# First norm of a two-block transformer kernel: odd tiles turned in idle PSUM banks, gain row spread by a 97-row product, rests made in the order of the values product

**Profile.** One profiled execution on the slowest core, in us unless ns is written; L12 is line 12 of the kernel. 1 busy time (PEld: TensorE's weight loads), 2 busy tenths in 40 slices (PEclk: granted clock), 3 DMA queues, 4 the chain that ended last, 5 costly groups with the idle time before them and its releaser, 6 DMA issues.

```text
span 1212.6 us, 16119 instructions
## 1 busy us (share of the span) xinstructions
PE 1189.5 (98%) x6066; PEld 988.9 (82%) x6066; DVE 734.9 (61%) x1116; ACT 618.6 (51%) x1043; POOL 150.3 (12%) x233
## 2 busy tenths in 40 slices
PE   8999999999999999999999999999999999999997
PEld 6788788678888888888788798888898888888885
DVE  5556567754333465775277676355647758559478
ACT  5556586666333245632566454343456355454463
POOL 3023224320000011000033100010001010000011
PEclk8999999999999999999999999999999999999999
DMA  5422233214433425342112345222286463653732
GB/s 181 104 68 53 53 105 105 52 36 111 115 87 104 166 78 176 88 140 70 52 54 105 124 137 174 87 72 68 87 242 141 138 153 91 211 119 85 210 70 87
DMA packets 151738, 133.33 MB, mean 110 GB/s; under 512 B 5297, under 2 KB 124145, under 8 KB 151666
## 3 DMA queue, kind: packets, MB, share of 16 engines
q1 hardware_dynamic: 144688, 113.39, 31.2%
q0 software_dynamic: 3456, 12.58, 5.5%
q10 hardware_dynamic: 3522, 6.39, 1.6%
HBM read 115.55 MB, written 4.22 MB: 99 GB/s over the span
## 4 chain that ended last, share of the span: by engine, by line
PE 89%; DVE 6%; ACT 3%; issue 1%; DMA 1%; SPq 0%; POOL 0%; POOLq 0%; ACTq 0%; DVEq 0%
PE lin L928 23%; PE lin L930 23%; PE lin L929 23%; PE tr L1107 2%; PE sc L930 2%; PE sc L929 2%; PE sc L928 2%; PE tr L1100 1%; DVE w_lo L2252 1%; PE sc L1117 1%; PE tr L928 1%; PE tr L929 1%; PE tr L930 1%; PE sc L1119 1%; DVE neg_max L2277 1%
## 5 line engine op out<-in xcount | busy, mean ns | idle before, releaser
L928 PE MATMUL lin<-h_hi,w_hi 128*128 128x512 f32 (+1 forms) x824 | 317.2, 385 | 0.4 <-DVE v_hl L2333 0.4
L930 PE MATMUL lin<-h_hi,w_lo 128*128 128x512 f32 (+1 forms) x824 | 309.5, 376 | 0.0
L929 PE MATMUL lin<-h_lo,w_hi 128*128 128x512 f32 (+1 forms) x824 | 309.1, 375 | 0.0
L2252 DVE TENSOR_TENSOR w_lo<-w_raw,w_hi 128x1024 fp32r<-128x1024 f32 x160 | 195.7, 1226 | 150.8 <-ACT w_hi L1542 149.9
L1542 ACT ACTIVATE w_hi<-w_raw 128x1024 fp32r<-128x1024 f32 x162 | 170.7, 1056 | 141.6 <-PE lin L930 53.8
L930 PEld LDWEIGHTS lin<-h_hi,w_lo 128*128 128x128 f32 x824 | 155.1, 188 | 28.4
L928 PEld LDWEIGHTS lin<-h_hi,w_hi 128*128 128x128 f32 x824 | 155.3, 189 | 27.8 <-issue 0.6
L929 PEld LDWEIGHTS lin<-h_lo,w_hi 128*128 128x128 f32 x824 | 155.5, 189 | 24.8 <-issue 0.2
L2277 DVE TENSOR_REDUCE neg_max<-sc 128x1 f32<-128x128 f32 (+3 forms) x112 | 52.4, 478 | 72.9 <-PE sc L1119 52.7
L2252 DVE TENSOR_TENSOR u_lo<-u_raw,u_hi 128x256 fp32r<-128x256 f32 (+2 forms) x48 | 37.3, 777 | 71.0 <-ACT u_hi L2151 38.5
L1584 ACT ACTIVATE p<-sc,neg_max 128x128 f32<-128x128 f32 (+1 forms) x80 | 42.2, 527 | 69.7 <-DVE neg_max L2277 69.3
(11 more groups left out here) (363 smaller groups left out, 2315.2 us busy)
## 6 DMA issues: line engine op xcount, KB each, us to landing
w_raw<-in_w_in SPq DMA_DIRECT2D x74, 512.0 KB, 3.9
w_raw<-in_w_up SPq DMA_DIRECT2D x32, 512.0 KB, 4.3
wd_b<-in_w_down SPq DMA_DIRECT2D x24, 512.0 KB, 5.2
w_raw<-in_w_out SPq DMA_DIRECT2D x16, 512.0 KB, 3.6
w_raw<-in_w_xkv SPq DMA_DIRECT2D x16, 512.0 KB, 3.9
x_m<-in_x SPq DMA_DIRECT2D x8, 512.0 KB, 6.0
w_raw<-in_w_branch SPq DMA_DIRECT2D x8, 512.0 KB, 4.0
w_raw<-in_w_xq SPq DMA_DIRECT2D x8, 512.0 KB, 3.8
```

The costliest lines, as they stand in the source:

```text
L928: pe.matmul(o, lh, rh, start=start, stop=False)
L929: pe.matmul(o, lh, rl, start=False, stop=False)
L930: return pe.matmul(o, ll, rh, start=False, stop=stop)
L2252: return dve.tensor_tensor(out, x, as_f32(hi), ALU.subtract)
```

**Starting point.**

- median of 3 runs: 1217.49 us (1216.93 to 1217.54)
- the profiled execution's own time: 1214.45 us
- its span: 1212.6 us
- PE busy (share of the span): 1189.5 us (98%)
- PEld (weight load) busy: 988.9 us (82%)
- DVE busy: 734.9 us (61%)
- ACT busy: 618.6 us (51%)
- POOL busy: 150.3 us (12%)
- chain that ended last: PE 89%, DVE 6%, ACT 3%, issue 1%, DMA 1%

**Reference program.**

```python
def rms_norm(x, g, eps):
    xf = x.astype(jnp.float32)
    y = xf * lax.rsqrt(jnp.mean(xf * xf, axis=-1, keepdims=True) + eps)
    return (y * g.astype(jnp.float32)).astype(x.dtype)

h = rms_norm(x, g_pre[l], NORM_EPS)            # (1, 512, 1024)
proj = jnp.einsum('bsd,dn->bsn', h, w_in[l])   # w_in: (1024, 6152)
qa, ka, va, fa, za, qb, kb, vb, zb, gates = jnp.split(proj, SPLIT_POINTS, axis=-1)
...                                            # two attentions, gates, a second block with
...                                            # two more attentions and an MLP of 4096
```

**Modification.**

- The gain row is loaded into partition 96 of its buffer instead of partition 0; VectorE sets partitions 0 to 95 to zero, and the spreading product takes 97 rows instead of one.
- In the first norm, tile 1 is turned into the banks `lin` 2 and 3 and tile 3 into the two banks `sc`; tiles 0 and 2 stay in `tr`. Of the waits ahead of turning only that of tile 2 for the rests of tile 0 remains.
- VectorE makes the rests of the turned halves in the order tile 0 half 0, tile 1 half 0, tile 0 half 1, tile 1 half 1, then tiles 2 and 3. Tile 0 is scaled in two halves, the first ahead of the variance of tile 1; the variances, scalings and rests of the later tiles are interleaved.
- The values product is made of blocks (tile, q) of six matmuls. A block begins when the rounded parts are there; its two matmuls with the rest of the weights and its two with the rest of h wait for these alone. The block (2, 0) stands between the turning of tiles 2 and 3.

```diff
--- before.py
+++ after.py
@@ -456,6 +456,7 @@
         w_hi_s = sem("w_hi_s")
         w_lo_s = sem("w_lo_s")
         ones_made = sem("ones_made")
+        gain_rows = sem("gain_rows")
         gain_spread = sem("gain_spread")
         lin_step = sem("lin_step")
         act_evac = sem("act_evac")
@@ -601,6 +602,18 @@
 
             return sum_bank(h)[:, 0:NT * HD].rearrange("p (t n c) -> p t n c", t=NT, c=LEVELS[lev])
 
+
+        norm1_rests = [(0, 0), (1, 0), (0, 1), (1, 1), (2, 0), (2, 1), (3, 0), (3, 1)]
+
+        def norm1_lo(*parts):
+
+            return max(norm1_rests.index(part) for part in parts) + 1
+
+        def turned_bank(r):
+
+            t, half = divmod(r - R0["norm1"], 2)
+            return {1: lin[:, 2 + half, :], 3: sc[:, half, :]}.get(t, tr[:, r % 2, :])
+
         def column(name):
             return a[name].rearrange("l d -> d l")
 
@@ -1093,11 +1106,13 @@
                 pe.wait_ge(h_ready, H0[name] + t + 1)
                 for half in range(2):
                     r = R0[name] + 2 * t + half
-                    if r >= 2:
+                    if name != "norm1":
                         pe.wait_ge(tr_lo, r - 1)
+                    elif t == 2:
+                        pe.wait_ge(tr_lo, norm1_lo((0, half)))
                     for b in range(4):
                         c = P * (4 * half + b)
-                        mm = pe.transpose(tr[:, r % 2, P * b:P * b + P], src[:, c:c + P], ident[:, :])
+                        mm = pe.transpose(turned_bank(r)[:, P * b:P * b + P], src[:, c:c + P], ident[:, :])
                     mm.then_inc(tr_done, 1)
 
             def turn_probs(r, src, n):
@@ -1188,8 +1203,9 @@
             for n in range(WARM):
                 pe.matmul(lin[:, 3, 0:P], ones[:, :], ones[:, :], start=True, stop=True)
             pe.wait_ge(gain_in[0], 16)
+            pe.wait_ge(gain_rows, 1)
             for j in range(2):
-                mm = pe.matmul(sc[:, j, :], ones[0:1, :], B["gain"][0:1, 0, T * j:T * j + T], start=True, stop=True)
+                mm = pe.matmul(sc[:, j, :], ones[0:97, :], B["gain"][0:97, 0, T * j:T * j + T], start=True, stop=True)
             mm.then_inc(gain_spread, 1)
             pe.wait_ge(consts_made, 1)
             hh, hl = B["h_hi"], B["h_lo"]
@@ -1198,30 +1214,55 @@
             for t in range(2):
                 turn_tile("norm1", t, B["x_m"][:, t, :])
 
-            def value_rows(pair, q):
+            def value_block(t, q, lo_last=True):
 
                 u, g = U["va"][q], G["va"][0]
-                split_done(pe, u)
                 wh, wl = slots(u, 2)
-                for t in (2 * pair, 2 * pair + 1):
-                    if q == 0:
-                        claim(g + t)
-                        pe.wait_ge(tr_lo, R0["norm1"] + 2 * t + 2)
+                o, c = bank(g + t), slice(P * t, P * t + P)
+                if q == 0:
+                    claim(g + t)
+                    if t >= 2:
+                        pe.wait_ge(tr_lo, norm1_lo((1, 0), (1, 1)))
+                pe.wait_ge(w_hi_s, u + 1)
+                pe.wait_ge(tr_hi, R0["norm1"] + 2 * t + q // 2 + 1)
+                for k in range(2):
+                    pe.matmul(o, hh[:, 2 * q + k, c], wh[:, k, :], start=(q == 0 and k == 0), stop=False)
+
+                def by_rest_of_w(last):
+                    split_done(pe, u)
                     for k in range(2):
-                        f, c = 2 * q + k, slice(P * t, P * t + P)
-                        mm = three(bank(g + t), hh[:, f, c], hl[:, f, c], wh[:, k, :], wl[:, k, :], f == 0, f == 7)
-                    if q == 3 or t == 3:
-                        mm.then_inc(lin_step, 1)
-
-            value_rows(0, 0)
-            value_rows(0, 1)
-            for t in range(2, 4):
-                turn_tile("norm1", t, B["x_m"][:, t, :])
-            value_rows(1, 0)
-            value_rows(1, 1)
+                        mm = pe.matmul(o, hh[:, 2 * q + k, c], wl[:, k, :], start=False, stop=(last and q == 3 and k == 1))
+                    return mm
+
+                def by_rest_of_h(last):
+                    pe.wait_ge(tr_lo, norm1_lo((t, q // 2)))
+                    for k in range(2):
+                        mm = pe.matmul(o, hl[:, 2 * q + k, c], wh[:, k, :], start=False, stop=(last and q == 3 and k == 1))
+                    return mm
+
+                if lo_last:
+                    by_rest_of_w(False)
+                    mm = by_rest_of_h(True)
+                else:
+                    by_rest_of_h(False)
+                    mm = by_rest_of_w(True)
+                if q == 3 or t == 3:
+                    mm.then_inc(lin_step, 1)
+
+            for t in range(2):
+                value_block(t, 0)
+            for t in range(2):
+                value_block(t, 1, lo_last=False)
+            turn_tile("norm1", 2, B["x_m"][:, 2, :])
+            value_block(2, 0)
+            turn_tile("norm1", 3, B["x_m"][:, 3, :])
+            value_block(2, 1)
+            for q in range(2):
+                value_block(3, q)
             for pair in range(2):
                 for q in range(2, 4):
-                    value_rows(pair, q)
+                    for t in (2 * pair, 2 * pair + 1):
+                        value_block(t, q)
             few_features("fa", hh, hl, (0, 1))
             for name in ("qa", "ka"):
                 t_groups(name, 0, 2, hh, hl)
@@ -1561,7 +1602,7 @@
 
             def turned_hi(r, out):
                 act.wait_ge(tr_done, r + 1)
-                act.activation(out, tr[:, r % 2, :].rearrange("p (b c) -> p b c", b=4), ACT.Copy).then_inc(tr_hi, 1)
+                act.activation(out, turned_bank(r).rearrange("p (b c) -> p b c", b=4), ACT.Copy).then_inc(tr_hi, 1)
 
             def turned_tile_hi(name, t, buf):
                 for half in range(2):
@@ -1652,7 +1693,7 @@
                     out = values_of(name)[:, t, :].rearrange("p (h s d) -> p h s d", h=8, s=2)[:, :, 0, :]
                     act.activation(out, bank(g).rearrange("p (h d) -> p h d", h=8), ACT.Copy).then_inc(act_evac, 1)
 
-            load(B["gain"][0:1, 0, :], a["g_pre"][0:1, :] if len(a["g_pre"].shape) == 2 else
+            load(B["gain"][96:97, 0, :], a["g_pre"][0:1, :] if len(a["g_pre"].shape) == 2 else
                  a["g_pre"].rearrange("(o d) -> o d", o=1), gain_in[0])
             act.wait_ge(ones_made, 1)
 
@@ -2239,13 +2280,16 @@
                 n = N0[name] + t
                 dve.scalar_tensor_tensor(out, x, rstd[:, n:n + 1], gain, ALU.mult, ALU.mult).then_inc(h_ready, 1)
 
+            def turned_half_lo(name, t, half, hi, lo):
+                r = R0[name] + 2 * t + half
+                k, c = slice(4 * half, 4 * half + 4), slice(P * t, P * t + P)
+                dve.wait_ge(tr_hi, r + 1)
+                dve.tensor_tensor(lo[:, k, c], turned_bank(r).rearrange("p (b c) -> p b c", b=4),
+                                  as_f32(hi[:, k, c]), ALU.subtract).then_inc(tr_lo, 1)
+
             def turned_tile_lo(name, t, hi, lo):
                 for half in range(2):
-                    r = R0[name] + 2 * t + half
-                    k, c = slice(4 * half, 4 * half + 4), slice(P * t, P * t + P)
-                    dve.wait_ge(tr_hi, r + 1)
-                    dve.tensor_tensor(lo[:, k, c], tr[:, r % 2, :].rearrange("p (b c) -> p b c", b=4),
-                                      as_f32(hi[:, k, c]), ALU.subtract).then_inc(tr_lo, 1)
+                    turned_half_lo(name, t, half, hi, lo)
 
             def lo_part(out, x, hi, scale=1.0):
                 if scale == 1.0:
@@ -2346,31 +2390,48 @@
                 lo_part(lo, src, hi).then_inc(y_lo_s, 1)
 
 
+            dve.memset(B["gain"][0:96, 0, :], 0.0).then_inc(gain_rows, 1)
             dve.wait_ge(consts_made, 1)
             def x_variance(t):
                 dve.wait_ge(sq_done, Q0["norm1"] + t + 1)
                 variance(N0["norm1"] + t)
 
-            def x_norm(t):
-                if t == 0:
-                    dve.wait_ge(gain_spread, 1)
-                normed("norm1", t, B["x_m"][:, t, :], B["x_m"][:, t, :], sc[:, :, :].rearrange("p a b -> p (a b)"), NT)
-
-            for t in range(2):
-                x_variance(t)
-            for t in range(2):
-                x_norm(t)
+            def x_norm(t, halves=(0, 1)):
+
+                dve.wait_ge(rstd_done, N0["norm1"] + t + 1)
+                c = slice(T * halves[0], T * halves[-1] + T)
+                ins = dve.scalar_tensor_tensor(B["x_m"][:, t, c], B["x_m"][:, t, c], rstd[:, t:t + 1],
+                                               sc[:, :, :].rearrange("p a b -> p (a b)")[:, c], ALU.mult, ALU.mult)
+                if halves[-1] == 1:
+                    ins.then_inc(h_ready, 1)
+
+            def h_rest(n):
+
+                turned_half_lo("norm1", *norm1_rests[n], B["h_hi"], B["h_lo"])
+
+            assert N0["norm1"] == 0
+            x_variance(0)
+            dve.wait_ge(gain_spread, 1)
+            x_norm(0, (0,))
+            x_variance(1)
```

(25 more changed lines are left out.)

**Estimate beforehand.** The prediction took TensorE's start to bound the kernel. Its terms, 2.7 (waits) + 0.3 (tile 0) + 0.6 (clock) less about 0.2 for waits partly hidden, gave 3.4 us, so 1214.1 us, range 1211.6 to 1216.2.

**Outcome.** Change in run time: -0.49%.

With the change the kernel took 1210.51 us (median of 4 runs, 1209.3 to 1211.6) against 1217.21 us before (4 runs, 1216.24 to 1217.54): a ratio of 0.9951, with a 95% interval of 0.9938 to 0.9964. Measured again beside the experiments, it was 1209.89 us against 1217.28 us, ratio 0.9942 (0.9929 to 0.9955). Faster, as forecast, but by 6.7 us and not by 3.4, and outside the range of 1211.6 to 1216.2 us. The profiled execution after took 1211.6 us, span 1209.7 us, 2.9 us less than the span before.

What follows compares the result with a forecast made beforehand.

Steps and rivals of the forecast that it cites:

- The stage and its bound: Start of the kernel: TensorE bounds it, runs without a pause from 24.5 us on, so earlier savings reach the end whole.
- The waits, 2.7 us less 0.2: Before the values: TensorE's three waits for rests of h go, 2.7 us, less about 0.2 net for partly hidden waits.
- the new waits that the prediction named: First norm and values: two short waits, for scaling tile 2 and its first rest, some 0.3 us each.
- Tile 0 scaled earlier, 0.3 us: First norm: scaling half of tile 0 ahead of the second variance brings the first transpose forward by about 0.3 us.
- The clock, 0.6 us: Values product: full speed is there before the values, so three matmuls save 0.6 us.
- the term for the transposes: Turning in the first norm: faster transposes alone bring little more, since rests come late on VectorE.
- The base: Whole kernel: the time of the kernel before, a median of 1217.49 us, from which 3.4 us were taken.

**Why the prediction was right in its direction and wrong in its size.**

The main cause of the measured 6.7 us is the start of the kernel: TensorE goes through the first norm and the values product 4.4 to 4.9 us sooner than in the trace that the prediction used (the product behind the values starts at 35.23 and 34.72 us instead of 39.61), and 5.1 to 5.6 us sooner than in a typical execution of the kernel before (40.33 us). Most of the rest belongs to a stretch at half clock near 475 us, worth 1.6 us, which two further traces of the kernel before have and one of two traces of the change. Traced executions that all have it can be compared: the kernel before took 1217.21 us, with the 97-row product alone 1215.94, with the idle banks as well 1214.38, and with the new order on top of both, which is the change, 1211.6; the change without the 97-row product took 1213.95 us. Each is one execution.

**The stage and its bound: right.** The prediction said that TensorE bounds the start, and that what comes off its path there reaches the end. The lead of 4.38 us at the values was 4.71 us at 450 us. TensorE does not run without a pause behind 24.5 us, though, as the prediction read it: it waits for VectorE and ScalarE for some 9 us more in the course of the kernel before. Nearly all of these waits stand in the kernel after too, and the lead passed through them. Most of what was lost of it went at the late stretch, and 2.9 us were left at the end of that trace.

**The waits, 2.7 us less 0.2: nearly right in sum.** Before, TensorE waited 1.10, 1.07 and 0.52 us for rests of h. After, waits of 0.20 and 0.34 us stand between the first transpose and the end of the values, 0.54 instead of 2.69, so 2.15 us were saved. These two are not the new waits that the prediction named, for the scaling of tile 2 and for its first rest, but waits for the scaling of tile 1 and for a rounded part of tile 2. And the prediction gave the first two of the old ones to the banks. With banks and spread only, and the old order of rests and blocks, 1.33, 0.79 and 0.86 us of waiting appeared at the value blocks, 2.98 us in all. So the banks alone move these waits and do not remove them; the order, in which a block asks for each rest only when it comes to it, does. What the banks brought on top of the 97-row product, 2.0 us at the product behind the values (39.75 to 37.73), is for the most part the clock, which then did not fall again. The order took the start of the product behind the values from 37.73 to 34.72 us.

**Tile 0 scaled earlier, 0.3 us: missed.** TensorE begins to turn tile 0 only when both halves are scaled, and the second half stands behind the variance of tile 1, so the split brings the first transpose forward by nothing: with the tile scaled whole (97-row product and banks, old order) it started at 8.27 us, in the two traces of the change at 8.78 and 8.32 us, against 8.47 before. It was at 8.78 since the scaling waited 1.32 us for the spreading product, which still ran at half clock and took 3.51 us.

**The clock, 0.6 us: the step that failed.** The prediction counted full speed only for the first value matmuls, and wrote faster transposes off as hidden behind VectorE. The 0.6 us for those matmuls came in (0.23 us each instead of 0.43), but the term for the transposes was put at nothing. The clock in fact stayed at full speed from 7.0 us on (5.8 in the second trace). The sixteen transposes of tiles 0 and 1 took 2.18 us instead of 3.91, 1.73 less, and that was not hidden: the first value matmuls need only the rounded parts of h and of the weights, not the rests that VectorE was still making, so the values began at 10.93 us instead of 13.13. Counted by starts, the way from the first transpose to the first value matmul was 4.66 us, 1.10 of it waiting, and became 2.15 us, 0.20 of it waiting: 1.6 us less of turning. At the start the sum so comes out 1.0 us above the forecast, 4.4 instead of 3.4: 1.6 us more for the transposes, 0.6 less for tile 0, 0.35 less for the waits, and 0.3 that stays without a name. With the spread taken out of the change the transposes were back at 1.97 and 1.91 us, the values began at 12.51, the product behind them at 37.22, and the kernel took 1212.19 us, 2.3 us more than the whole. The spread alone, though, left the kernel at 0.9992 of its time (0.9983 to 1.0001; the medians are 1.3 us apart): there tile 1 waited 2.16 us instead of 1.10 for the same rest, and the clock fell as that wait ended. The parts are not additive. The spread keeps the clock, the banks let the turning use it, and the order lets the values begin behind it.

**The base: the second step that failed, and it is what put the time outside the range.** With the transposes' 1.6 us added the forecast would have been 1212.5 us, still inside. The sum was made from a trace of an execution of 1214.45 us and taken off a median of 1217.49 us. That execution was an unusually quick one of the kernel before: 23 others had a median of 1217.28 us, with 1214.11 as the lowest. Two more traces, of executions of 1217.21 and 1217.78 us, show what it lacked. Their gain product ran at half clock throughout (3.78 us instead of 2.16) and the first rise of the clock on record came at 15.7 and 16.2 us; that is 0.7 and 0.9 us at the end of the values. And both lost 1.6 us at half clock near 477 us. Neither trace of the change has so late a rise (7.0 and 5.8 us). A prediction that started from the trace's own time, 1214.45 less 3.4, would have said 1211.1.

By the Trainium skill, "TensorE: Matmul & The Clock Gate", Part 1, the throttled clock is the default, activity of the array releases it, and the interval over which activity is judged runs free of the kernel's start. The traces agree as far as they go: the kernel before rose to full speed once at 4.2 us and twice only at 15.7 and 16.2 us, with the same instructions.

What stays open is the stretch near 475 us. The change does not touch the work there. It is present in both slower traces of the kernel before and absent in the quick one, present in one trace of the change (1211.6 us) and absent in the other (1209.89 us). The times hint that it is rarer under the change: of its nine executions seven took 1209.1 to 1210.2 us at a mean granted clock of 0.998, like the one traced without the stretch, and two took 1211.6 us, while of 23 executions of the kernel before 16 took 1216.9 us or more. That would account for most of what the start leaves of the 6.7 us. It is not shown: only five executions of these two kernels were traced, and why the stretch comes in some and not in others was not tested.

**What to carry to other kernels.**

Price a clock repair by the chain, not by the faster instructions alone: here the repair alone was worth 1.3 us by the medians, with an interval that includes nothing, while a wait stood behind the faster transposes, and 2.3 us once banks and order had removed that wait. When a wait on a buffer goes, look where the consumer waits next; a consumer that asks for each operand just before it is used picks up what a freed buffer offers. And before taking a saving off a median, compare the profiled execution's own time with the runs: 2.5 us below their lowest means that it lacks something that the others pay for. Nor does a granted clock of 1.00 ahead of the first recorded change say that the engine ran at full speed: the durations of like instructions decide.

**What the runs showed of the hardware.**

In these traces a one-row product with 512 columns did not bring up or hold the clock as the same product of 97 rows did. With one row, the clock either fell again at 7.7 us (first trace before) or showed no rise until 13.8, 15.7 and 16.2 us; with 97 rows, it was up at 4.7 to 7.0 us in all four traces that have them. In three of these it stayed up; in the fourth TensorE then waited 2.16 us, and the clock was at 0.5 from 11.5 us on, for 3.4 us. Four traces of either form are few, since the moment of the rise differs between executions of one kernel. With 97 rows the spreading itself was not quicker while the clock was low: 3.51 us, the last 0.2 of them at full speed, against 3.78.

Transposes follow the clock: eight 128x128 ones took 1.09 us at full speed and 1.97 us at half. The kernel before shows the same instructions at 1.03 and 1.16 us for tiles 2 and 3 and at 1.97 and 1.94 us for tiles 0 and 1.
